# Feed-forward stage by Strassen's recursion: seven block products for eight, in three token blocks

**Profile.** The page is one execution under the profiler, slowest core; times in us unless marked ns, Lnnn a source line. Parts: engine busy times, 40 slices in busy tenths (PEclk is TensorE's granted clock), DMA queues, the critical chain, the costliest instruction groups (busy, mean ns, idle before and its releaser), DMA issues.

```text
span 2862.0 us, 50826 instructions
## 1 busy us (share of the span) xinstructions
PE 2720.5 (95%) x17652; PEld 2587.4 (90%) x17652; DVE 1259.9 (44%) x2438; ACT 926.4 (32%) x1969; POOL 1350.5 (47%) x1844
## 2 busy tenths in 40 slices
PE   5899999996999999997999999999999999999995
PEld 4799999995888888885999999999999999999995
DVE  7643330016666667675551166215621463136302
ACT  4322241123444444442322222222222222222221
POOL 4311113122555555552655556555555555555553
PEclk9899999995999999998999999999999999999998
DMA  5332233234344344333344444443444444444432
GB/s 199 111 105 79 72 84 93 79 96 121 100 114 114 113 113 113 110 107 118 125 132 128 129 128 128 141 131 115 141 140 130 124 140 132 126 135 134 123 113 74
DMA packets 225945, 336.76 MB, mean 118 GB/s; under 512 B 78426, under 2 KB 161562, under 8 KB 223018
## 3 DMA queue, kind: packets, MB, share of 16 engines
q1 hardware_dynamic: 206266, 333.15, 38.0%
q10 hardware_dynamic: 19584, 2.36, 0.5%
HBM read 265.67 MB, written 69.78 MB: 117 GB/s over the span
## 4 chain that ended last, share of the span: by engine, by line
PE 81%; DVE 3%; ACT 1%; issue 1%; DMA 0%; ACTq 0%; SPq 0%; DVEq 0%
PE a_fr L134 9%; PE a_inv L134 9%; PE a_inv L132 8%; PE a_fr L132 8%; PE a_inv L133 8%; PE a_fr L133 8%; PE a_wide_prod_pair L132 3%; PE a_wide_one_one L132 3%; PE a_wide_one_one L134 2%; PE a_wide_one_one L133 2%; PE a_wide_prod_pair L134 2%; PE a_wide_prod_pair L1651 2%; PE a_wide_prod_pair L133 2%; PE a_wide_one_one L1613 1%; PE a_fr L1528 1%; PE a_wide_one_one L1575 1%
## 5 line engine op out<-in xcount | busy, mean ns | idle before, releaser
L940 POOL TENSOR_TENSOR c_w_lo<-c_raw,c_w_hi 128x512 fp32r<-128x512 f32 x640 | 851.2, 1330 | 631.8 <-ACT c_w_hi L963 631.7
L963 ACT ACTIVATE c_w_hi<-c_raw 128x512 fp32r<-128x512 f32 x640 | 405.0, 633 | 1052.0 <-PE a_fr L134 516.2
L134 PE MATMUL a_fr<-c_mid_hi,c_w_lo 128*128 128x416 f32 x1280 | 451.8, 353 | 0.0
L134 PE MATMUL a_inv<-c_h_hi,c_w_lo 128*128 128x416 f32 x1280 | 451.6, 353 | 0.0
L132 PE MATMUL a_inv<-c_h_hi,c_w_hi 128*128 128x416 f32 x1280 | 450.0, 352 | 0.0
L132 PE MATMUL a_fr<-c_mid_hi,c_w_hi 128*128 128x416 f32 x1280 | 448.3, 350 | 0.0
L133 PE MATMUL a_inv<-c_h_lo,c_w_hi 128*128 128x416 f32 x1280 | 447.0, 349 | 0.0
L133 PE MATMUL a_fr<-c_mid_lo,c_w_hi 128*128 128x416 f32 x1280 | 446.7, 349 | 0.0
L1079 DVE COPY c_out<-a_fr 128x416 f32 x40 | 23.7, 592 | 627.3 <-PE a_fr L134 627.3
L2336 POOL TENSOR_TENSOR b_lane_t<-b_lane_a,b_lane_n 128x60 f32<-128x60 f32 (+24 forms) x558 | 161.6, 290 | 190.7 <-DMA b_lane_a<-scratch_at_lanes 148.4
L133 PEld LDWEIGHTS a_fr<-c_mid_lo,c_w_hi 128*128 128x128 f32 x1280 | 240.5, 188 | 4.0
(11 more groups left out here) (275 smaller groups left out, 4612.8 us busy)
## 6 DMA issues: line engine op xcount, KB each, us to landing
c_raw<-in_w_ff SPq DMA_DIRECT2D x320, 512.0 KB, 3.6
scratch_proj<-a_row SPq DMA_DIRECT2D x22, 1152.0 KB
b_qkv<-scratch_proj SPq DMA_DIRECT2D x18, 768.0 KB, 6.0
a_raw<-in_w_in SPq DMA_DIRECT2D x23, 512.0 KB
a_x<-in_x SPq DMA_DIRECT2D x18, 512.0 KB, 3.6
scratch_h_rows<-a_h SPq DMA_DIRECT2D x18, 512.0 KB
b_lane_a<-scratch_at_lanes SPq DMA_DIRECT2D x72, 128.0 KB, 2.7
b_res<-scratch_h_rows SPq DMA_DIRECT2D x18, 512.0 KB, 3.3
```

The costliest lines, as they stand in the source:

```text
L134: return pe.matmul(out, w_lo, x_hi, start=False, stop=last)
L940: pool.tensor_tensor(w_lo[:, p % 2, ks, :], raw[:, p, ks, :], w_hi[:, p % 2, ks, :].bitcast(F32), ALU.subtract).then_inc(w_lo_done, 1)
L963: act.activation(w_hi[:, p % 2, ks, :], raw[:, p, ks, :], ACT.Copy).then_inc(w_hi_done, 1)
```

**Old kernel.**

| what | before |
|---|---|
| median time | 2861.43 us |
| span of the profiled execution | 2862.0 us |
| TensorE (PE) busy, share of the span | 2720.5 us, 95% |
| VectorE (DVE) / ScalarE (ACT) / GpSimd (POOL) busy | 1259.9 / 926.4 / 1350.5 us |
| matmuls of the feed-forward products | 7680, 128x416 each |
| splits of feed-forward weights on POOL | 640 of 128x512, mean 1330 ns |
| the same on ACT | 640 of 128x512, mean 633 ns |
| DMA over the span | 336.76 MB, 118 GB/s |
| time after the last matmul (2840 to 2862 us) | PE 0.00 us busy |

**Computes.**

```python
def post_sublayers(h, mix, w_o, ln1_g, ln1_b, w_ff1, w_ff2, ln2_g, ln2_b):
    h = layer_norm(DEEP_ALPHA * h + mix @ w_o, ln1_g, ln1_b)
    f = jnp.square(jax.nn.relu(h @ w_ff1)) @ w_ff2
    return layer_norm(DEEP_ALPHA * h + f, ln2_g, ln2_b)
```

**Change tried.** The stage now works in 3 blocks of 2 x 348 (last: 2 x 344) tokens. Each product of a block is one of Strassen's (Winograd's form): tokens, rows of the weights and columns of the weights are cut in two, and seven products of half-size blocks, of sums of tokens and sums of weights, stand for eight. A "hidden" group makes four quarter products of one pair of hidden units' columns, an "out" group takes one chunk of the hidden units to the outputs; a block has 16 of each, in the order of `ORDER`. Sums of weights are made and split during the first token block, written to DRAM as split pairs, and read back in the two others; the three parts that are plain weights are loaded and split in every block. VectorE combines the seven products out of PSUM; ScalarE does the squared ReLU and the high parts. Outputs are kept in SBUF in five accumulators (`acc`), to which VectorE adds every product. The whole stage is unrolled.

```diff
-BLOCK = 416
-BLOCKS = OUT_ROWS // BLOCK
+PAIRS, CHUNKS2, GROUPS = 16, 8, 32
+WIDTHS, WIDEST = (348, 348, 344), 348
+BLOCKS, BLOCK = 3, 696
+PARTS = 7
+RAW_PARTS, SUM_PARTS = (0, 4, 5), (1, 2, 3, 6)
+AHEAD, W_SLOTS = 4, 5
+B11, T2, T3, T1, B21, T4, B22 = range(PARTS)
+def group_order():
+    order = [("hidden", 0, 0)]
+    for c in range(CHUNKS2):
+        order.append(("hidden", 2 * c + 1, 0))
+        if c < CHUNKS2 - 1:
+            order.append(("hidden", 2 * c + 2, 0))
+        order += [("out", c, 0), ("out", c, 1)]
+    return order
...
+    SUMMED_IN = (("u2", "c11"), ("u2",), ("d21", "e22"), ("e22", "e12"), ("c11",), ("d21",), ("e12",))
...
     def sync(sp, hooks):
...
+        def store_sums(n):
+            g, s = n // PARTS, n % PARTS
+            for part, w in enumerate((w_hi, w_lo)):
+                sp.dma_start(io["sums"][g, SUM_PARTS.index(s), part], f32(w[:, n % W_SLOTS, :])).then_inc(sum_moved[n % W_SLOTS], 16)
+        def load_sums(n):
+            g, s = n // PARTS % GROUPS, n % PARTS
+            sp.wait_ge(made, made_by(n - W_SLOTS))
+            for part, w in enumerate((w_hi, w_lo)):
+                sp.dma_start(f32(w[:, n % W_SLOTS, :]), io["sums"][g, SUM_PARTS.index(s), part]).then_inc(sum_moved[n % W_SLOTS], 16)
...
     def tensor(pe, hooks):
...
+        def hidden_part(b, g, k, s):
+            n, w = (b * GROUPS + g) * PARTS + s, WIDTHS[b]
+            bank_free(n, 1)
...
+            weights(n)
+            for k4 in range(4):
+                cols = slice(k4 * P, k4 * P + P)
+                last = three_products(pe, hidden_bank(n, w), w_hi[:, n % W_SLOTS, cols], w_lo[:, n % W_SLOTS, cols],
+                                      x[s][:, 0, k4, 0:w], x[s][:, 1, k4, 0:w], k4 == 0, k4 == 3)
+            last.then_inc(made, 2)
+        def out_part(b, g, c, mm, s):
...
+            weights(n)
+            pe.wait_ge(mid_lo_done, mid_count(b, 2 * c + 1, s))
+            for side in range(2):
+                bank_free(n, side)
+                for j in range(2):
+                    cols = slice((2 * j + side) * P, (2 * j + side) * P + P)
+                    hi, lo = mids(2 * c + j, s, w)
+                    last = three_products(pe, out_bank(n, side, w), w_hi[:, n % W_SLOTS, cols], w_lo[:, n % W_SLOTS, cols],
+                                          hi, lo, j == 0, j == 1)
+                last.then_inc(made, 1)
...
     def gpsimd(pool, hooks):
+        def low(n):
+            pool.wait_ge(w_hi_done, SPLITS[n])
+            pool.tensor_tensor(w_lo[:, n % W_SLOTS, :], source(n)[:, :], f32(w_hi[:, n % W_SLOTS, :]), ALU.subtract).then_inc(w_lo_done, 1)
...
     def vector(dve, hooks):
+        def sums(g, which):
...
+            if which == 0:
...
+                dve.tensor_tensor(raw[8][:, :], r21[:, :], r22[:, :], ALU.add).then_inc(summed, 1)
...
+        def after(b, k, i):
...
+            def add(out, one, s, done=0):
+                if done:
+                    dve.wait_ge(u_done, 7 * q + done)
+                dve.tensor_tensor(part[out], part[one], hidden_bank(n + s, w), ALU.add).then_inc(u_done, 1)
...
+            if i == 8:
...
+                dve.tensor_tensor(part[T1], part[T3], part[B11], ALU.subtract).then_inc(t_done, 1)
...
+            if i >= 10:
+                for s in ((B11, T2), (T3, T1), (B21, T4), (B22,))[i - 10]:
+                    hi, lo = mids(k, s, w)
+                    dve.wait_ge(mid_hi_done, mid_count(b, k, s))
+                    dve.tensor_tensor(lo, plain(k, s, w), f32(hi), ALU.subtract).then_inc(mid_lo_done, 1)
+        def evict(b, c, mm, s, side):
...
+            for name in SUMMED_IN[s]:
+                here = acc[name][k][:, 0:w]
...
+                else:
+                    dve.tensor_tensor(here, here, bank, ALU.add).then_inc(acc_done, 1)
...
+                late = ORDER[g - 1][1]
+                if late < PAIRS - 1:
+                    after(b, late, s + PARTS)
...
+            if b == 0:
+                if s == 1:
+                    sums(g, 3)
+                if s in (1, 2, 3) and g + 1 < GROUPS:
+                    sums(g + 1, s - 1)
```

More of the change, by code:

```diff
@@ L728, in mlp_stage @@
+ORDER = group_order()
+PLACE = {what: g for g, what in enumerate(ORDER)}
 def mlp_stage(nc, ctx, io, project):
     m = Memory(nc, ctx, "c", spent=project.sems)
[L731 to L739, removed]
@@ L749, in mlp_stage @@
[L749 to L757, removed]
@@ L773, in mlp_stage @@
[L773 to L792, removed]
@@ new lines, in mlp_stage, with f32, tile, made_by @@
+    SUMMED_IN = (("u2", "c11"), ("u2",), ("d21", "e22"), ("e22", "e12"), ("c11",), ("d21",), ("e12",))
+    ADDS = [len(names) for names in SUMMED_IN]
+    OUTS_IN_LATE, OUTS_IN_EARLY = ("e12", "e22"), ("c11", "d21")
+    def f32(ap):
+        return ap.bitcast(F32)
+    def tile(b, kind, k, mm, s=0):
+        return (b * GROUPS + PLACE[kind, k, mm]) * PARTS + s
+    def made_by(n, half=1):
+        return 2 * n + half + 1
+    def split_here(n):
+        return n < PER or n % PARTS in RAW_PARTS
@@ new lines, in splits @@
+    def splits(n):
+        return sum(split_here(i) for i in range(n + 1))
+    SPLITS = [splits(n) for n in range(ALL)]
+    STORES = [sum(i % PARTS in SUM_PARTS for i in range(n % W_SLOTS, min(n, PER), W_SLOTS)) for n in range(ALL + W_SLOTS)]
+    STORED = [sum(i % PARTS in SUM_PARTS for i in range(r, PER, W_SLOTS)) for r in range(W_SLOTS)]
+    LOADS = [sum(i % PARTS in SUM_PARTS and i >= PER for i in range(n % W_SLOTS, n + 1, W_SLOTS)) for n in range(ALL)]
+    RINGS = [sum(i % PARTS in RAW_PARTS for i in range(PER, n)) for n in range(ALL)]
@@ new lines, in reads_done, with hidden_bank, out_bank, had_bank_before @@
+    def reads_done(n, side):
+        b, g, s = n // PER, n // PARTS % GROUPS, n % PARTS
+        kind, k, mm = ORDER[g]
+        if kind == "out":
+            return acc_done, evictions(b, k, mm, s, side)
+        q = b * PAIRS + k
+        return (u_done, 7 * q + (1, 2, 4, 5, 6, 7)[s - 1]) if s else (mid_steps, stepped(q, "copy"))
+    def hidden_bank(n, w):
+        return banks[n % 3][:, 0:w]
+    def out_bank(n, side, w):
+        return banks[n % 3 + (0 if side else 3)][:, 0:w]
+    def had_bank_before(n, side):
+        n -= 3
+        while not side and n >= 0 and ORDER[n // PARTS % GROUPS][0] == "hidden":
+            n -= 3
+        return n
@@ L1424, in all_stored, with mixed_read @@
             sp.wait_ge(s["h1t_out"], 16 * TILES)
-        feed.sync(sp, {6: lambda: store_rows(END), 7: lambda: store_cols(END), "all": all_stored})
+        def mixed_read():
+            sp.wait_ge(s["state_out"], 32)
+            sp.wait_ge(s["kv_out"], 64)
+            sp.wait_ge(s["mix_lo_done"], by(END, 2))
+        feed.sync(sp, {"mixed": mixed_read, "rows": lambda: store_rows(END), "columns": lambda: store_cols(END), "all": all_stored})
         sp.wait_ge(s["state_out"], 32)
```

889 lines of the change are left out of this document (586 added, 303 removed).

**Outcome.** Run time went up by 1.7%.

The changed kernel takes 2909.95 us (median of four runs, 2906.32 to 2914.12) against 2862.42 us for the kernel before in the same comparison: a ratio of 1.0167, 95% interval 1.0152 to 1.0181. It is slower by 47.5 us; 2772 us had been predicted, 2860 at most.

A forecast was written before the change was run, and what follows sets the result against it. TensorE was taken to bound the kernel: 2861 - 177 (matmuls) + 48 (first block) + 20 (later blocks) + 20 (changes of blocks and end) = 2772 us, between 2715 and 2860; faster 0.78.

The forecast's parts named there:

- The saving on TensorE: Feed-forward matmuls: 7680 taking 1452 us become 8064 narrower ones taking 1275 us, removing 177 us if TensorE stays the bound.
- The pace of the matmuls: Feed-forward stage on TensorE: 0.44 ns per column with almost no fixed part, so 0.158 us for 348 columns.
- The first token block: VectorE's SBUF-to-SBUF operations and GpSimd's splits exclude each other, about 28.5 us against 25.4: 3 us in 16 pairs, 48 us.
- The later blocks between their ends: Only output groups that also finish a hidden pair overload VectorE; three banks of slack hide most: 20 us lost.
- Reloading the split sums: Later blocks: 2.9 MB asked of the DMA engines in 12.7 us, 227 GB/s, which should fit.
- Changes of blocks and the end: Changing blocks, and a last normalisation of 696 tokens after the last matmul: 20 us.
- The other side: VectorE's waits behind GpSimd add up, setting the pace in all blocks: 190 us lost, about 2893 us; slower 0.18.

**Why the prediction was wrong.**

It said 2772 us, the kernel takes 2909.95. The saving on TensorE was right, and what VectorE, GpSimd and the changes of blocks give back was put at 88 us (48 in the first token block, 20 in the later ones, 20 for changes of blocks and the end) where it is 221. Of the 133 us between them 104 lie at the starts and ends of the blocks and behind the last (less the waits that the kernel before had too), and 37 in the middle of the first block; the middles of the later blocks came out 8 better. The largest cause that a run took away by itself is that VectorE waits for GpSimd's splits in the first block: 92 us.

**The pace of the matmuls: right.** 0.158 us for 348 columns was predicted, 0.159 measured; 8064 of them take 1278 us where 7680 took 1452. That is 174 us saved, 177 predicted.

**The first token block: right in kind, half in size. Without these collisions the kernel would be the faster one.** The prediction charged 48 us because VectorE's operations with two operands in SBUF and GpSimd's splits exclude each other. Measured are 85 us in the middle of that block, and more at its ends: with GpSimd's splits of this block cut to one column, and VectorE's work left whole, the kernel took 2818 us (one run), 92 less, 42 us faster than the kernel before. A subtraction of 348 columns then took 515 ns instead of 951. Two steps of the estimate failed. It took the 19 operations that collide and the 14 splits, 28.5 us put one behind the other, as all that bears on the pace, and left out of it that VectorE has 28 operations that read PSUM besides: per 168 matmuls VectorE was busy for 21.6 us without the collisions (226.8 us for 1765 matmuls) and for 29.7 with them (257.2 for 1454), since a subtraction that meets a split lasts until that split ends; where GpSimd had four splits in a row, two subtractions took 2.30 us. And it added up over a hidden and an output group, as if the work were spread evenly; but the late steps of a hidden group (VectorE's last subtractions on its results) fall beside the output groups, where VectorE is busy for 36.2 of 38.0 us, while beside the hidden groups it is busy for 21.5 of 27.9. A slip went the other way: the sum was set against 25.4 us of TensorE, where the prediction's own pace gives 26.5 for 168 matmuls. With 26.5 the term would have been 32 us and not 48, so that it came as near as it did by luck.

The runs that vary one part of this agree. Sums of weights cut to one column left two output groups at 34.8 us (37.9 before), and one of the one-column sums still took 717 ns (another 151). Half of the late steps moved beside the hidden groups gave 12.7 us, so the uneven load is the smaller part. A sum that reads one operand from PSUM took 687 ns, beside 1070 for two SBUF operands. Splits in halves took 18.6 us off although GpSimd was busy longer, so it is the wait for the instruction in progress and not GpSimd's total. Doubled stores of the sums left the output groups at 38.0 us, so DMA is not the cause.

The Trainium skill states this in "SBUF — State Buffer", section "SBUF: two separate sides": VectorE with two SBUF inputs and a GpSimd operation that reads SBUF share a port pair as an exclusive lock for a whole instruction. The trace agrees: subtractions at 951 ns beside the splits, 515 without them, and PSUM readers at 503 beside them.

**The later blocks between their ends: better than predicted.** 20 us were put there, since VectorE would be overloaded beside some output groups; 12.5 are lost, nearly all of it in the first two output groups behind a change of blocks. From there on TensorE is busy without a gap, 26.7 us for 168 matmuls, and VectorE is not overloaded: 24.1 of 26.7 us beside output groups. Reloading the split sums fits there at 213 to 221 GB/s, as the prediction said.

**Changes of blocks and the end: the term that failed most.** 20 us were put for them and for a last norm of 696 tokens. Of the changed kernel's 227.6 us beyond the matmuls' pace, 97.3 lie in the first three hidden groups of the three blocks and 32.9 in the last three groups of each; 15 more come behind the last matmul. The kernel before had 17.8 us of such loss in all its stage. (At the first block's start and end 13 us of it are the collisions again: they went with GpSimd's splits.) The prediction saw a norm of more tokens, and missed that three jobs meet at a change of blocks: that norm, the next block's tokens, and the reloaded sums of weights. Shown by taking them away one by one: with the norm between blocks on 16 columns the third block's first three groups (40 us at their pace) fell from 73.9 to 60.4 us, without new tokens as well to 49.8. In the second block they fell from 71.6 to 62.8, and leaving out the new tokens too changed nothing (62.9): of the 22.8 us above the pace that remain there, 16.4 are waits for reloaded rests (the low parts of the sums), of the 10.2 in the third block 5.6. Without new tokens alone the kernel took 28.4 us less, with the small norm alone 13.2, with both 33.9; counted from the stage's first matmul, which leaves out what the stages before vary by, 26.9, 17.8 and 38.2 (one run each). At the start of the second block, transfers of 116 partitions (gain and shift of the norm) held four of sixteen DMA engines, and a rest queued behind them landed after 12.4 us (median 4.1). On 128 partitions it landed after 7.4 us and TensorE's wait for rests fell from 9.3 to 1.2 us, but the kernel still took 2909.6: a wait of 5.0 us for one of VectorE's additions stood in its place.

The Trainium skill's "DMA: Bandwidth & Descriptors", section "Why a DMA increments its semaphore by 16 and not by 1", says that the number of engines is the largest up to 16 that divides the slowest dimension of both sides of the transfer. The trace agrees: 116 gives four, seen as 0.2 to 0.3 of the engines at about 100 GB/s.

**The sum.** -174 on the matmuls, +84.9 and +12.5 in the middles, +97.3 and +32.9 at the blocks' ends, +15 behind them, less the 17.8 us of waits that the stage had before and 3.6 us by which it now starts earlier: +47.2. Measured: +47.5.

**The other side, as the prediction named it,** was that VectorE's waits behind GpSimd add up to 32 us per hidden and output group in the first block and 28 in the others, 2893 us. The first block came out so, at 33.0 (28.0 and 37.9 for two of each); the others run at 26.7. The chance of 0.18 for slower was too small: the prediction's own numbers put the work that collides above TensorE's time in the first block, so that any unevenness had to count in full.

**What the runs made of it.** With fewer colliding operations (two sums in PSUM, merged instructions, late steps moved) and two banks for the norm the kernel came to 2861.7 us, even with the kernel before. Transfers on 16 engines made 2848.5 of it (the time behind the last matmul fell from 48.1 to 41.0 us, the rest of the gain lies in the blocks), and GpSimd's splits in halves 2824.7, 1.3% faster than before (ratio 0.9866, 0.9850 to 0.9881). Against the kernel before as it stands seven products do pay; no run gives that kernel transfers worked over in the same way. The merged instructions were tried only together with the rest.

**What stays open:** the 22.8 us at the start of the second block and the 10.2 of the third with norm and tokens taken away; no run takes the waits for reloaded rests away there as well. And the 31.5 us of the first block's first three groups, where no block lies before: 9.6 went with GpSimd's splits, what holds the rest was not taken apart.

**What to carry to other kernels.**

Seven products for eight move work from TensorE to VectorE: sum VectorE's time for each stretch between two hand-overs, not for the stage, and count an operation with two SBUF operands beside a GpSimd instruction as lasting until that instruction has ended (here 1.19 us in the mean instead of 0.51). Where the two must share a stretch, keep one operand in PSUM, make fewer and longer operations on VectorE and shorter ones on GpSimd. Where a loop has few, large blocks, price each change of blocks by itself, with all that meets there; and let the partitions of a transfer be a multiple of 16 (here 128 or 112 in place of 116).

**What the runs showed of the hardware that had not been expected.**

- A longer total of GpSimd work can make the kernel faster: halved splits kept GpSimd busy for 215.7 instead of 171.0 of 290 us and took 18.6 us off.
- After its waits TensorE's matmuls of 348 columns started 0.29 us apart instead of 0.159, the granted clock's lower level of 1.2 GHz for 2.4: 124, 64 and 70 matmuls in the three blocks, some 34 us (258 times 0.13); 134 of them, some 17 us, in the first three groups of the blocks. The granted clock over the first three groups of a block was 0.81, 0.90 and 0.84.
- A transfer on few DMA engines delays those queued behind it: 12.4 us for 256 KB behind four transfers of 116 partitions, 7.4 behind the same four on 128, 4.1 in the median.
- Cutting the stores of y at 112 rows brought the end forward by 7.6 us, more than the 5 expected at most.
